# Recurrence inputs of a two-block network: projections as products of split parts, one working set per unit

### Which function is being tuned?

```python
def rwkv7_time_mix(x, ...):
    xx = token_shift(x) - x
    xm = x[None] + xx[None] * mix[:, None, None, :]
    r, k, v = jnp.einsum('nbsd,nde->nbse', xm[:3], w_rkv)
    xv, xw, xa, xg = xm[2], xm[3], xm[4], xm[5]
    w_log = -jax.nn.softplus(-(w0 + jnp.tanh(xw @ w1) @ w2)) - 0.5
    decay = jnp.exp(-jnp.exp(w_log.astype(f32)))
    ...
    a = jax.nn.sigmoid(a0 + (xa @ a1) @ a2)
    g = jax.nn.sigmoid(xg @ g1) @ g2
    heads = lambda t: t.reshape(B, S, H, N)
    kk = heads(k * k_k).astype(f32)
    kk = kk / jnp.maximum(jnp.sqrt(jnp.sum(kk * kk, -1, keepdims=True)), 1e-12)
    k = k * (1 + (a - 1) * k_a)
    rh, kh, vh, ah = heads(r), heads(k), heads(v), heads(a)
    ...
    _, y = lax.scan(_wkv7_step, state0, xs)
    ...
    bonus = jnp.sum(rh * kh * r_k, -1, keepdims=True) * vh
    y = (y.astype(x.dtype) + bonus.reshape(B, S, D)) * g
    return y @ w_o, v_first
```

### What was edited?

- The three weight matrices (per unit) and the three kept mixtures (once) are split into a high part, written by ScalarE as a copy into the type F32R, and a low part, the difference, written by VectorE over the float32 original. Each k/r/v product becomes three F32R products (high x high, high x low, low x high) by the helper `product3`, which other stages use already. The low-rank products and the sums with ones stay float32.
- The high parts of the next unit's weights are made by ScalarE behind the root, the low parts by VectorE behind the third result of `arbk`.
- The product of r, r_k and kn is one instruction; its sum over the heads is put behind k of the next unit, and the bonus follows in the next unit.
- The two masking products ahead of the scan are replaced by a copy of 8 columns and a memset of 8 columns. kk is evicted from PSUM with its scale by ScalarE.
- `arbk`, a, decay, r and k have one buffer instead of two; `arbk` is stored by itself as soon as it is whole, and the next unit waits for that store. The units are unrolled.

The core of the diff:

```diff
-    LOW = {3: ((0, 64, 0),), 4: ((64, 64, 1),), 5: ((128, 128, 2), (256, 32, 3))}
+    LOW = {3: (0, 64, 0), 4: (64, 64, 1)}
+    LATE = ((128, 128, 0), (256, 32, 1))
     ROWS = (slice(0, 64), slice(64, P), slice(0, P), slice(0, 32))
     ORDER = (4, 3, 1, 0, 2, 5)
     AT = {n: j for j, n in enumerate(ORDER)}
-    with phase(nc, "small_loaded", "w0_loaded", "w1_loaded", "mixed", "low_done", "low_ready",
+    SPLIT = (1, 0, 2)
+    NTH = {what: s for s, what in enumerate(SPLIT)}
...
-        hold = sb("ri_hold", [P, GIVEN])
-        xm = sb("ri_xm", [P, 3, KD, T])
-        mid = sb("ri_mid", [P, 4, T])
-        wt = sb("ri_w", [P, 2, 3, KD, P])
-        wu = sb("ri_wu", [P, 2, 4, P])
-        w0 = sb("ri_w0", [P, 2, KD])
-        cols = sb("ri_cols", [P, 3, KD])
-        start = sb("ri_start", [P, 2, T])
-        ones = sb("ri_ones", [P, P])
...
-        work = sb("ri_work", [P, 28, T])
-
-        dx, xl = work[:, 4:12], work[:, 12:28].rearrange("p (u k) t -> p u k t", u=2)
-
-        a5 = work[:, 0:10].rearrange("p (u n) t -> p u n t", u=2)
-        kk, sq, nrm, kn, b, c, cp, rc, t1, t2 = (work[:, n, :] for n in range(10, 20))
-        arbk = work[:, 20:28].rearrange("p (u n) t -> p u n t", u=2)
...
+        dx, early = work[:, 0:8], (work[:, 8:16], xw[:, 2])
+        r, k_, dec, a = (work[:, n, :] for n in range(4))
+        v = work[:, 4:6]
+        arbk = work[:, 6:10]
+        kk, kn, first, c, cp, rc, nrm = (work[:, n, :] for n in range(10, 17))
+        sq, b = t1, t2
...
+                def store_arbk(n, done):
+                    sp.wait_ge(parts_done, parts(n, 4))
+                    sp.dma_start(d["arbk"][n], arbk).then_inc(done, 16)
...
-                with sp.Fori(0, KD // 2 - 1) as i:
-                    for u in range(2):
-                        store(i, u)
-                        load(i + 1, u)
+                sp.wait_ge(mixed, 6 * KD)
+                sp.wait_ge(low_done, 4)
+                sp.dma_start(ones[:], d["ones64"]).then_inc(ones_loaded, 16)
+                load(1)
+                for n in range(KD - 2):
+                    sp.wait_ge(bank_done, copies(n, 5))
+                    load(n + 2)
+                    store_arbk(n, arbk_stored)
+                    store(n)
...
-                pe.wait_ge(small_loaded, 80)
-                pe.wait_ge(mixed, 6 * KD)
                 pe.wait_ge(low_ready, 4)
...
+                def sum_rk(n):
+                    pe.wait_ge(rk_done, n + 1)
+                    pe.matmul(two[:, 1, :], ones[:], t1[:], start=True, stop=True).then_inc(rk_summed, 1)
+                for n in range(KD):
+                    u = n % 2
+                    pe.wait_ge(w_loaded[u], 16 * LOADS * (n // 2 + 1))
+                    for j, what in enumerate(ORDER):
+                        if n:
+                            pe.wait_ge(copied, copies(n - 1, what))
+                        if what < 3:
+                            pe.wait_ge(w_hi, splits(n, what))
+                            pe.wait_ge(w_lo, splits(n, what))
+                            for k in range(KD):
+                                if n == 0:
+                                    pe.wait_ge(x_hi, NTH[what] * KD + k + 1)
+                                    pe.wait_ge(x_lo, NTH[what] * KD + k + 1)
+                                if what == 0 and k == KD // 2:
+                                    if n == 0:
+                                        pe.wait_ge(ones_loaded, 16)
+                                    else:
+                                        pe.wait_ge(rooted, n)
+                                    pe.wait_ge(squared, n + 1)
+                                    pe.matmul(two[:, 0, :], ones[:], sq[:], start=True, stop=True).then_inc(summed, 1)
+                                mm = product3(pe, acc[:, j, :], (wh[u][:, what, k, :], wl(u, what)[:, k, :]),
+                                              (xh[:, what, k, :], xlow[:, what, k, :]), k == 0, k == KD - 1)
+                        elif what == 5:
+                            pe.matmul(acc[:, j, :], wu[:, u, 1, :], mid[:, 1, :], start=True, stop=False)
+                            mm = pe.matmul(acc[:, j, :], wu[0:32, u, 2, :], mid[0:32, 2, :], start=False, stop=True)
+                        else:
+                            rank = ROWS[LOW[what][2]]
+                            mm = pe.matmul(acc[:, j, :], wu[rank, u, 0, :], mid[rank, 0, :], start=True, stop=True)
+                        mm.then_inc(bank_done, 1)
+                        if what == 1 and n:
+                            sum_rk(n - 1)
+                sum_rk(KD - 1)
...
+                def split_w(n, what):
+                    act.wait_ge(w_loaded[n % 2], 16 * LOADS * (n // 2 + 1))
+                    act.activation(wh[n % 2][:, what], raw(n % 2, what), ACT.Copy).then_inc(w_hi, 1)
...
+                for what in SPLIT:
+                    split_w(0, what)
+                low_out(0)
+                low_out(1)
+                for s, what in enumerate(SPLIT):
+                    for k in range(KD):
+                        act.wait_ge(mixed, (3 + s) * KD + k + 1)
+                        act.activation(xh[:, what, k], xw[:, what, k], ACT.Copy).then_inc(x_hi, 1)
...
                             if what == 1:
-                                act.wait_ge(copied, i * 12 + (6 * u + j + 7))
-                                act.activation(sq, a5[:, u, 1], ACT.Square, scale=cols[:, 0, q]).then_inc(squared, 1)
-                                act.wait_ge(summed, n + 1)
-                                act.wait_ge(nrm_used, n + 1)
-                                act.activation(nrm, two[:, 0, :], ACT.Sqrt).then_inc(rooted, 1)
+                                ins = act.activation(kk, acc[:, j, :], ACT.Copy, scale=cols[:, 0, n:n + 1])
+                        ins.then_inc(copied, 1)
+                        if what == 1:
+                            act.wait_ge(copied, copies(n, 1))
+                            if n:
+                                act.wait_ge(rk_summed, n)
+                            act.activation(sq[:], kk, ACT.Square).then_inc(squared, 1)
+                            act.wait_ge(summed, n + 1)
+                            if n:
+                                act.wait_ge(nrm_used, n)
+                            act.activation(nrm, two[:, 0, :], ACT.Sqrt).then_inc(rooted, 1)
+                            if n + 1 < KD:
+                                for to in SPLIT:
+                                    split_w(n + 1, to)
...
+                def lower_w(n, what):
+                    u = n % 2
+                    dve.wait_ge(w_hi, splits(n, what))
+                    dve.tensor_tensor(wl(u, what), raw(u, what), wh[u][:, what].bitcast(F32), ALU.subtract).then_inc(w_lo, 1)
...
                 dve.wait_ge(rows_stored, 16 * TT)
-                for what in (1, 0, 2):
+                dve.wait_ge(low_done, 2)
+                for what in SPLIT:
                     for k in range(KD):
-                        mixture(xm[:, what], what, k)
-                dve.wait_ge(small_loaded, 80)
+                        mixture(xw[:, what], what, k)
+                    lower_w(0, what)
+                for what in SPLIT:
+                    for k in range(KD):
+                        dve.wait_ge(x_hi, NTH[what] * KD + k + 1)
+                        dve.tensor_tensor(xlow[:, what, k], xw[:, what, k], xh[:, what, k].bitcast(F32),
+                                          ALU.subtract).then_inc(x_lo, 1)
+                dve.wait_ge(small_loaded, 48)
                 dve.wait_ge(mixed, 6 * KD)
                 dve.wait_ge(low_done, 4)
-                cp64 = cp.rearrange("p (e t) -> p e t", t=RC)
-                c64 = c.rearrange("p (e t) -> p e t", t=RC)
+                def by_chunk(t):
+                    return t.rearrange("p (e t) -> p e t", t=RC)
+                cp64, c64, dec64, first64 = by_chunk(cp), by_chunk(c), by_chunk(dec), by_chunk(first)
+                dve.memset(first, 0.0).then_inc(mix_steps, 1)
+                dve.wait_ge(mix_steps, KD + 2)
                 dve.memset(cp, 1.0).then_inc(parts_done, 1)
                 dve.wait_ge(parts_done, 1)
...
+                def bonus_of(n):
+                    u = n % 2
+                    if n >= 2:
+                        dve.wait_ge(stored[u], 16 * STORES * (n // 2))
+                    dve.wait_ge(copied, copies(n, 5))
+                    dve.wait_ge(rk_summed, n + 1)
+                    dve.tensor_tensor(bonus[:, u], two[:, 1, :], v[:, u], ALU.mult).then_inc(parts_done, 1)
+                    dve.wait_ge(parts_done, 5 * n + 7 if n + 1 < KD else parts(n, 5))
+                    dve.sem_inc(bonus_done, 1)
+                for n in range(KD):
+                    q = slice(n, n + 1)
+                    base = n * KS
+                    steps = 0
+                    def step(ins, wait=True):
+                        nonlocal steps
+                        ins.then_inc(dve_steps, 1)
```

(183 more changed lines are left out.)

106 lines of the change are left out of this document (14 added, 92 removed).

### What does the profiler show before the change?

How to read it: one execution, slowest core, us unless ns; L and a number is a source line. 1 busy time by engine, 2 the same in 40 slices (tenths; PEclk the granted TensorE clock), 3 DMA queues, 4 the chain that set the end, 5 groups by cost and what they waited for, 6 DMA issues and landing times. The chain is left out here.

```text
span 3668.3 us, 58620 instructions
## 1 busy us (share of the span) xinstructions
PE 3477.6 (95%) x22263; PEld 2859.1 (78%) x22263; DVE 2290.1 (62%) x3624; ACT 1477.7 (40%) x2438; POOL 1327.2 (36%) x821
## 2 busy tenths in 40 slices
PE   7999989899988999899999899999999998899998
PEld 5787867788988999888888544788888874678887
DVE  5713168325999887788888866555576335756642
ACT  4212246333545897333333233223255313435540
POOL 3723400434776334543222011331244521423452
PEclk9999999899999999999999999999999999999999
DMA  8633410645668889999999535212333341033331
GB/s 295 217 100 122 160 49 1 228 140 172 213 221 271 318 318 338 365 369 368 358 352 351 175 112 156 77 55 83 117 92 103 115 145 70 1 107 90 100 118 58
DMA packets 367110, 651.16 MB, mean 178 GB/s; under 512 B 23944, under 2 KB 227593, under 8 KB 363717
## 3 DMA queue, kind: packets, MB, share of 16 engines
q1 hardware_dynamic: 321468, 475.37, 39.2%
q0 software_dynamic: 36864, 134.23, 9.8%
q10 hardware_dynamic: 8584, 38.89, 2.7%
HBM read 557.64 MB, written 96.00 MB: 178 GB/s over the span
## 5 line engine op out<-in xcount | busy, mean ns | idle before, releaser
L100 PE MATMUL ex_hb<-wb_x_hi,ex_uh 128*128 128x384 f32 x1024 | 350.3, 342 | 18.0 <-POOL ex_ul L1705 11.8
L101 PE MATMUL ex_hb<-wb_x_lo,ex_uh 128*128 128x384 f32 x1024 | 344.2, 336 | 0.0
L102 PE MATMUL ex_hb<-wb_x_hi,ex_ul 128*128 128x384 f32 x1024 | 344.1, 336 | 0.0
L100 PE MATMUL es_ob<-es_vh,es_ah 128*128 128x512 f32 x768 | 300.1, 391 | 11.2 <-DVE es_al L2077 11.2
L102 PE MATMUL es_ob<-es_vh,es_al 128*128 128x512 f32 x768 | 299.7, 390 | 0.0
L101 PE MATMUL es_ob<-es_vl,es_ah 128*128 128x512 f32 x768 | 299.7, 390 | 0.0
L100 PE MATMUL pf_acc<-wb_x_hi,pf_wh 128*128 128x512 f32 (+2 forms) x768 | 289.7, 377 | 5.0 <-POOL pf_wl L2460 4.4
L102 PE MATMUL pf_acc<-wb_x_hi,pf_wl 128*128 128x512 f32 (+2 forms) x768 | 289.2, 377 | 0.0
L101 PE MATMUL pf_acc<-wb_x_lo,pf_wh 128*128 128x512 f32 (+2 forms) x768 | 289.1, 376 | 0.0
L2056 POOL DMA_INDIRECT es_near<-in_peer_v,wb_picked x128 | 163.2, 1275 | 340.8 <-DVE wb_po L2080 334.7
L743 POOL TENSOR_TENSOR ip_wl<-ip_raw,ip_wh 128x512 fp32r<-128x512 f32 x128 | 190.7, 1499 | 219.7 <-ACT ip_wh L666 219.5
(11 more groups left out here) (544 smaller groups left out, 8867.7 us busy)
## 6 DMA issues: line engine op xcount, KB each, us to landing
ex_u<-in_uT SPq DMA_DIRECT2D x128, 512.0 KB, 4.7
es_v<-in_peer_v SPq DMA_DIRECT2D x31, 2048.0 KB, 16.9
ip_raw<-in_w_in SPq DMA_DIRECT2D x112, 256.0 KB, 4.0
scratch_act<-ex_ge SPq DMA_DIRECT2D x128, 192.0 KB, 4.8
scratch_G<-eg_gates ACTq DMA_DIRECT2D x12, 2048.0 KB, 9.2
es_ge<-scratch_act SPq DMA_DIRECT2D x31, 768.0 KB, 6.2
es_g<-scratch_G SPq DMA_DIRECT2D x31, 768.0 KB, 9.9
fo_raw<-in_w_up SPq DMA_DIRECT2D x44, 512.0 KB, 5.2
```

What stands on the lines that cost most here:

```text
L100: pe.matmul(out, left[0], right[0], start=start, stop=False)
L101: pe.matmul(out, left[0], right[1], start=False, stop=False)
L102: return pe.matmul(out, left[1], right[0], start=False, stop=stop)
```

### What were the times without the change?

| | |
|---|---|
| time, median of 3 runs | 3674.42 us (3672.91 to 3676.45) |
| profiled execution: time, span | 3670.33 us, 3668.3 us |
| TensorE busy, share of the span | 3477.6 us, 95% |
| VectorE busy | 2290.1 us, 62% |
| ScalarE busy | 1477.7 us, 40% |
| GpSimd busy | 1327.2 us, 36% |
| start of the stage (first difference of the mixtures) | 2068.0 us |
| first and last k/r/v product of the units | 2107.8 us, 2310.8 us |
| eviction of the gate, first and last of the 8 units | 2133.6 us, 2313.4 us |
| last instruction of VectorE in the stage (bonus of unit 7) | 2314.50 us |

### What was predicted before the run?

TensorE was taken to bound the stage: six units at 4.4 us return 26 us, the start's 5 us loss and the end's 5 us gain leave about 26, less a few for waits and clock: 3651 us, range 3641 to 3664.

### What happened to the run time?

Run time went down by 0.5%.

The changed kernel takes 3656.02 us (median of 5 runs, 3653.15 to 3658.02) against 3674.81 us before (5 runs beside them). The ratio is 0.995, 95% interval 0.9938 to 0.9961: 18.8 us less. The profiled execution took 3657.12 us, its span is 3655.1 us.

A forecast was written before the change was run, and what follows sets the result against it.

The forecast's parts named there:

- the main cause: TensorE in each unit: three F32R products cost 0.68 us against 0.85 for one float32 product; 4.4 us less per unit.
- the term for the end: Last unit of the stage: it ends some 5 us sooner behind its k.
- VectorE stays under TensorE: VectorE in each unit: some 19 us of work, still under TensorE's 21.3 us.
- The cycle from k through root, reciprocal, three results and the low weight to the next k: Chain between units: about 14 us, against 16 us of TensorE's own work in between.
- The start: Units 0 and 1: VectorE's low parts delay the chain, TensorE idles about 10 us, k of unit 1 ends about 5 us later.
- the "few" taken off at the end: Whole sum: a few us off the gain of about 26, for missed waits and a lower clock after idle time.
- its way to a slower kernel: Units: `arbk` stores, weight loads and VectorE's chain form one cycle, 28 us a unit; with the longer start about 3695 us.

### Why was the prediction right, and which of its steps was wrong?

The prediction was 3651 us, 23 us less than before; measured are 3656.0 us, 18.8 us less. The direction and the main cause were right, the term for the end had the wrong sign, and one term came out right for a reason that was only half seen.

- **The main cause: three F32R products take less of TensorE's time than one float32 product.** TensorE is busy throughout in the units of both kernels, so their price is the period. It was put at 3 x 0.225 us against 0.85 us, a unit at 21.3 instead of 25.7 us; the traces have 21.3 and 25.7. The step is right. With float32 products and all the rest of the change a unit takes 25.5 us. Over the six units between the gate of unit 1 and that of unit 7 the change saves 26.1 us, more than the whole gain of 18.8; 24.9 of them go when the float32 products come back.
- **VectorE stays under TensorE: right, by little.** Forecast were some 19 us a unit; it is busy 19.95 us of 22.0, which is 19.3 of 21.3. The cycle from k through root, reciprocal, three results and the low weight to the next k was put at 14 us against 16 of TensorE's own work. It does not hold TensorE up, but in the last round (end of k of unit 6 at 2255.8 us to the low weight of k of unit 7 at 2271.4) it takes 15.6 us, and the product that needs it starts 0.2 us later. In the other rounds the margin is 0.5 to 1.9 us. Part of the excess is the maximum of the root and 1e-12 on VectorE, 1.31 us where it took 0.42 before.
- **The start: right to a microsecond, partly by two omissions that cancel.** VectorE was to start unit 0 near 2124 us (2124.7) and to deliver the low weights of unit 1 15 us later (2139.6). k of unit 1 was to end 5 us later than before; counted from the stage's start it ends at 79.7 us instead of 74.6, 5.1 later. The sum left out that the old kernel loses 3.2 us to a low clock in unit 0, and it had the low clock of the new one only among the "few" taken off at the end: TensorE was to idle about 10 us; it idles 7.2 us, then runs 13 products at 0.43 us instead of 0.23, 2.6 us more. In unit 0 too it waits 6.0 us for the first low part of a mixture and runs 12 products at that pace; this costs nothing, as k of unit 1 waits for VectorE anyway. With 28 products of no use in the idle time k of unit 1 took 5.6 instead of 8.2 us and the stage was 3.3 us shorter. That VectorE's 24 low parts of the mixtures are what holds the start was shown by leaving them out: 3639.7 us, 16.3 us less.
- **The end: wrong.** "The last unit ends some 5 us sooner behind its k." From the end of k of unit 7 the stage needs 24.5 us (2277.2 to 2301.7) where it needed 22.1 (2296.6 to 2318.7): 2.4 us more, a miss of 7.4 us. The sum took the store of the single `arbk` buffer as done in time. In the last unit it is issued right behind six loads for the next stage, VectorE waits 3.98 us for it, TensorE 3.63 us for VectorE, and then runs at half clock. With that store issued ahead of the loads the wait was gone and the stage needed 4.9 us less behind its last gate. The term was too large without the store as well: from the end of k of unit 7 the stage then took 19.6 us, 2.5 less than before and not 5. Sixteen products at 0.68 instead of 0.86 us save 2.9 us there, but the sum of r times k of unit 6, 0.86 us, now stands behind that k; the traces have 14.8 instead of 16.8 us up to the gate. The prediction had the store only in its way to a slower kernel, as something of each unit; in units 1 to 6 it costs at most 0.7 us. The "few" taken off "for waits that I miss and a lower clock" took up some 3 us of the miss: that the time came within 5 us of the forecast is in that part luck.
- **Not in the prediction: the rest of the change gains as well, but not in company with the products.** With float32 products and the rest of the change the kernel takes 3664.7 us, 9.7 us under the kernel before (ratio 0.9974, 0.9964 to 0.9985), mostly because unit 0 no longer waits for the last mixture (in the kernel before, 6.69 us of waiting and 3.2 us lost to half clock behind it). With that wait put back it takes 3672.7 us, ratio 0.9998 (0.9988 to 1.0007). With split products this head start is lost, as VectorE is then behind with the low parts: the first product of k starts 41.5 us behind the stage's start, against 32.7 with float32 products and 39.8 in the kernel before. Seen from the kernel with float32 products the split products bring 8.7 us of time (6.8 us of the stage in the traces: 24.9 us in six units, less 12.6 us until the gate of unit 1 and 5.5 us behind the last gate). Split products in the old schedule were not run, so how the 18.8 us divide between the products and the rest is known from this side only.

The Trainium skill, "TensorE: Matmul & The Clock Gate", section "What's actually happening", says that the array runs throttled by default and activity releases the throttle; the traces agree, with products 0.43 us apart behind 7.2 us of idling and 0.23 us apart later. The Trainium skill, "DMA: Bandwidth & Descriptors", section "Queues, rings and completion order", says that on each DMA engine descriptors are consumed in ring order; the store of `arbk` agrees: behind the loads it landed after 10.7 us and held VectorE for 3.98, ahead of them it landed after 5.0 and held it for none.

Open: between the first masked product of the next stage and the first sums of the one behind it the runs took 210.4 to 214.5 us, with the largest value in the changed kernel's profile. The two stages are alike in all kernels here, TensorE shows idle time there that nothing in the trace releases, and the value goes up and down without regard to the change. Its cause was not tried.

### What carries over to other kernels?

- Where an engine is full in a repeated unit, a cheaper instruction pays per unit, but what it needs beforehand is paid once in series: here 26.1 us in six units, against 3.2 us at the start and 4.4 us at the end. Work out the first and the last unit by themselves, as a chain of waits; the steady state does not tell of them.
- A buffer made single turns its store into a wait for the next unit. Look at what is issued ahead of that store on the same queue in every unit, above all in the last, where the next stage's loads are.
- When a change has several parts, the part that was not meant to gain may do so: with float32 products a wait for the last of 24 mixtures, taken off, was worth 8.0 us of time by itself.
- An engine that is off the limit on average can still have no slack in its chain: here VectorE's low weight came 0.2 us ahead of the product that needs it. Estimated from the same trace, a still cheaper product could save at most 2 us a unit, as VectorE is busy for 19.3 of 21.3 us.

### What did the runs show of the hardware?

- Idle time of TensorE costs twice: once as such, and once as half clock behind it. Behind 3.63 us of waiting the last sum took 2.07 instead of 1.02 us, with a granted clock of 0.92 in the window around it. Behind 28 products of no use and 1.53 us of waiting the first product took 0.47 us instead of 0.77, at a granted clock of 1.00.
- At full clock F32R products of [128, 128] by [128, 512] start 0.227 us apart here, at half clock 0.427 us. The Trainium skill, "TensorE: Matmul & The Clock Gate", section "Wait — 56ns, not 53.3ns?", has 215.7 and 426.7 ns for 512 columns; the low level agrees, at full clock the measurement is 11 ns above it, and decides.
- The same in-place maximum of [128, 512] on VectorE took 0.42 us in unit 0 and in the kernel before, where GpSimd was idle at that time, and 1.31 us in later units of the changed kernel, where GpSimd worked on the gate and the bonus. The Trainium skill, "GPSIMD Engine Reference", section "1. Specifications", says that GpSimd's SBUF interfaces are shared with VectorE; the numbers agree with that, but no run here took GpSimd's work away, so the cause is not shown.
